# The second half's mean and variance products issued one group later in a two-layer streaming encoder trunk

## The diff under test

The call of `half_sums` for the second half moves from behind group 1 to behind group 2. Group at holds the products of tile k = at with the weight tiles that have joined (`late_tiles(2, 4)`): groups 0 and 1 have 2 pairs of weight and input tile, group 2 has 5, group 3 has 3, group 4 has 8, the others 4. A pair is two matmuls with xh in its own group and one with xl in the next. The spread stays behind group 5. No instruction is added or taken away.

```diff
                 first_pairs(l, name, 0, normed(of, norm, 0), groups,
-                            {1: lambda: half_sums(of, norm, 1), 5: lambda: half_spread(of, norm, 1)})
+                            {2: lambda: half_sums(of, norm, 1), 5: lambda: half_spread(of, norm, 1)})
```

## The program it belongs to

```python
def layer_norm(x, g, b):
    xf = x.astype(jnp.float32)
    mu = xf.mean(-1, keepdims=True)
    var = jnp.square(xf - mu).mean(-1, keepdims=True)
    return ((xf - mu) * lax.rsqrt(var + LN_EPS) * g.astype(jnp.float32)
            + b.astype(jnp.float32)).astype(x.dtype)
...
for l in range(DEPTH):
    x = layer_norm(ALPHA * x + 0.5 * swiglu(x, ffn_w12[l, 0], ffn_w3[l, 0]), ln_g[l, 0], ln_b[l, 0])
    y = hybrid_mixer(x, mix_w_in[l], ...)
    x = layer_norm(ALPHA * x + y, ln_g[l, 1], ln_b[l, 1])
    x = layer_norm(ALPHA * x + memory_cross_attention(x, mem, ...), ln_g[l, 2], ln_b[l, 2])
    x = layer_norm(ALPHA * x + 0.5 * swiglu(x, ffn_w12[l, 1], ffn_w3[l, 1]), ln_g[l, 3], ln_b[l, 3])
```

## Where the time went without the edit

| what | value |
|---|---|
| median of 3 runs | 3099.35 us |
| profiled execution, its own time | 3102.16 us |
| its span in the profile | 3100.3 us |
| PE (matmuls) busy | 3025.0 us, 98% |
| PEld (weight loads) busy | 2533.3 us, 82% |
| DVE (VectorE) busy | 1495.9 us, 48% |
| ACT (ScalarE) busy | 717.2 us, 23% |
| POOL (GpSimd) busy | 1752.4 us, 57% |
| share of the chain that ended last: PE / DVE | 91% / 6% |

### Profiler output for the unedited kernel

How to read it: one execution, slowest core, us unless ns; L and a number is a source line. 1 busy time by engine, 2 the same in 40 slices (tenths; PEclk the granted TensorE clock), 3 DMA queues, 4 the chain that set the end, 5 groups by cost and what they waited for, 6 DMA issues and landing times.

```text
span 3100.3 us, 41585 instructions
## 1 busy us (share of the span) xinstructions
PE 3025.0 (98%) x15344; PEld 2533.3 (82%) x15344; DVE 1495.9 (48%) x2284; ACT 717.2 (23%) x1445; POOL 1752.4 (57%) x992
## 2 busy tenths in 40 slices
PE   8999999999999999999999999999999999999998
PEld 7888886777888978888888888767778888788887
DVE  3332379666537235332243323786665471453313
ACT  1110124422222423110121102244222133231102
POOL 7666663543456745666656665635343558466664
PEclk9999999999999999999999999999999999999999
DMA  4222321211122312222222233212111224122231
GB/s 157 95 101 101 107 93 44 75 62 55 57 94 92 127 67 88 95 96 101 101 90 95 96 107 107 88 43 74 62 55 62 95 82 143 55 95 95 95 102 69
DMA packets 81089, 272.58 MB, mean 88 GB/s; under 512 B 8416, under 2 KB 16864, under 8 KB 80960
## 3 DMA queue, kind: packets, MB, share of 16 engines
q1 hardware_dynamic: 75808, 264.27, 24.6%
q10 hardware_dynamic: 5024, 5.92, 0.6%
q0 software_dynamic: 128, 0.56, 0.0%
HBM read 268.62 MB, written 2.10 MB: 87 GB/s over the span
## 4 chain that ended last, share of the span: by engine, by line
PE 91%; DVE 6%; issue 1%; ACT 1%; DMA 0%; SPq 0%; ACTq 0%; DVEq 0%
PE acc L652 81%; PE aux L652 8%; DVE dc L1940 1%; PE aux L907 0%; DVE lc L1940 0%; DVE xf L2049 0%; DVE xf L1857 0%; PE aux L1146 0%; DVE dc L2083 0%; DVE xl L1773 0%; DVE xf L1854 0%; DVE ml L1773 0%; DMA xf<-in_xT 0%; DVE gt L2045 0%; PE aux L1291 0%
## 5 line engine op out<-in xcount | busy, mean ns | idle before, releaser
L616 POOL TENSOR_TENSOR wl<-raw,wh 128x1024 fp32r<-128x1024 f32 x496 | 1216.7, 2454 | 80.9 <-ACT wh L1363 40.8
L619 POOL TENSOR_SCALAR wh<-raw 128x1024 fp32r<-128x1024 f32 x480 | 528.5, 1101 | 1232.2 <-PE acc L652 845.7
L652 PE MATMUL acc<-xh,wh 128*128 128x512 f32 (+1 forms) x2688 | 1028.4, 387 | 17.2 <-ACT xh L1363 14.5
L652 PE MATMUL acc<-xh,wl 128*128 128x512 f32 (+1 forms) x2688 | 990.5, 373 | 0.0
L652 PE MATMUL acc<-xl,wh 128*128 128x512 f32 (+1 forms) x2688 | 951.4, 373 | 0.0
L652 PEld LDWEIGHTS acc<-xh,wh 128*128 128x128 f32 x2688 | 516.2, 192 | 108.9 <-issue 22.7
L652 PEld LDWEIGHTS acc<-xh,wl 128*128 128x128 f32 x2688 | 516.6, 192 | 82.7 <-issue 5.7
L652 PEld LDWEIGHTS acc<-xl,wh 128*128 128x128 f32 x2688 | 489.5, 191 | 88.3
L1773 DVE TENSOR_TENSOR hl<-tmp,hh 128x512 f32 x88 | 237.9, 2704 | 81.6 <-ACT hh L1363 81.6
L652 PE MATMUL acc<-hh,wl 128*128 128x512 f32 (+1 forms) x704 | 264.6, 376 | 0.0
L652 PE MATMUL acc<-hl,wh 128*128 128x512 f32 (+1 forms) x704 | 264.6, 376 | 0.0
(11 more groups left out here) (300 smaller groups left out, 4022.7 us busy)
## 6 DMA issues: line engine op xcount, KB each, us to landing
raw<-in_stream SPq DMA_DIRECT2D x496, 512.0 KB, 3.2
xf<-in_xT SPq DMA_DIRECT2D x2, 1024.0 KB, 10.1
bias_back<-in_table ACTq DMA_DIRECT2D x2, 1024.0 KB, 8.3
mraw<-in_memT ACTq DMA_DIRECT2D x2, 1024.0 KB, 5.3
out_xT<-xf SPq DMA_DIRECT2D x16, 128.0 KB, 1.7
gate_w<-in_gate_w ACTq DMA_DIRECT2D x2, 512.0 KB, 5.3
sc<-in_ba_w ACTq DMA_DIRECT2D x2, 256.0 KB, 5.6
mask_bits<-in_masks POOLq DMA_DIRECT2D x1, 416.0 KB, 6.9
```

Of the source, the lines that this page charges most:

```text
L616: pool.tensor_tensor(wl[:, s, :], raw[:, s, :], wh[:, s, :].bitcast(F32), ALU.subtract).then_inc(unit_split, 1)
L619: pool.tensor_scalar(wh[:, s, :], raw[:, s, :], 1.0, 0.0, ALU.mult, ALU.add).then_inc(hi_step, 1)
L652: return pe.matmul(out, w, x, start=start, stop=stop, skip_group_check=True)
```

## Forecast, written ahead of the run

Bound by TensorE and, behind each norm, by the VectorE, ScalarE, TensorE chain delivering normed tiles. About 2 us gained less about 1 us for the clock: 1 us faster, 3098.3 us, range 3093 to 3104.

## Timing with the edit

Change in run time: +0.24%.

The changed kernel takes 3107.5 us (median of 12 runs, 3105.17 to 3109.24); the kernel before took 3099.89 us beside it (12 runs). The ratio is 1.0024 with a 95% interval of 1.0015 to 1.0032: slower by 7.6 us, outside the range that was forecast. The profiled execution took 3109.17 us, with a span of 3107.4 us.

A forecast was written before the change was run, and what follows sets the result against it.

The forecast's parts named there:

- VectorE and ScalarE set when TensorE can go on: Behind each norm: the last y_sum, VectorE and ScalarE come no sooner, so TensorE does group 2 early, then waits for tile 4.
- what that gains: At the seven places: 0 to 0.56 us each from doing group 2 early, say 2 us in all.
- The bound of 0.56 us: Layer 0's norm 0: ScalarE ends tile 4's high part at 385.26, group 4 starts at 385.82; at most 0.56 us to gain.
- the clock's term: Before group 4: idle time moves there and the lower clock falls on work that nothing hides, costing about 1 us.
- the half clock of the kernel before: Behind the y_sum gap: TensorE at 0.50 of full clock, said to hide in time it would have waited anyway.
- the strongest way to the other side: Groups from 4 on: about 4 us at half speed, costing 2 us at three or four places, 3106 us.
- the slower outcome: Whole kernel: slower by over 0.2%, given a chance of 0.15.

## Looking back

### Why the prediction was wrong

In what follows, a place is the hand-over behind one of seven norms. It runs from the first half's spread (the products that hand that half's mean and rate to all partitions) to the second half's spread. Between them TensorE does groups 0 to 5 of the next projection, one for each input tile, and the sums' products that were moved.

**Right: VectorE and ScalarE set when TensorE can go on.** The prediction said that doing group 2 early only moves TensorE's wait to the next tile, since neither the last y_sum nor tile 4 comes sooner. The profile after shows it: the waits for y_sum fell from 10.1 us in eight to 0.6 us in one, waits for normed tiles rose from 14.5 us in 5 to 26.7 us in 20, and in layer 0's norm 0 VectorE took the sums 9.54 us behind the first half's spread before and 9.53 after.

**Right in sum: what that gains.** It expected 0 to 0.56 us at each place, about 2 us in all. Over the seven places TensorE started group 4 sooner by 2.9 us in one pair of profiles and by 2.2 in another. In layer 0's norm 0 it was 0.52 us (13.63 us behind the spread before, 13.11 after), in layer 1's almost nothing (13.12 and 13.10). The bound of 0.56 us, read off one place, was too low for norm 1: 0.88 us in both layers (13.60 and 13.61 before, 12.72 and 12.73 after).

**Wrong: the size of the clock's term.** It allowed "about 1 us" for "where the idle time moves to before group 4 and the lower clock then falls on work that nothing hides". This term decided the outcome, and it was about 8.5 us: from the start of group 4 to the second half's spread the seven places took 40.3 us in all in both profiles of the changed kernel, and 31.8 at full clock, with TensorE's waits filled. The kernel before took 33.6 and 31.7 us there in two profiles, 6.7 and 8.6 less than the changed kernel; less the gain above, that leaves the seven places 3.75 and 6.38 us longer. In the kernel before, the wait for y_sum came first and the half clock then lay, in layer 0's norm 0, on groups 2 and 3, which for the most part only fill the time until tile 4 arrives. In the changed kernel group 2 runs at full clock but for its last five products, TensorE stands idle before group 3 (0.79 us) and before group 4 (1.94 us in layer 0, 2.49 in layer 1), and half clock lies on group 4 and what follows, where TensorE's own work sets the time. From group 4 to the second half's spread the same work took 4.53 us before and 5.83 after in layer 0, 5.79 and 6.70 in layer 1, and 4.30 us at full clock. Nor was the half clock of the kernel before hidden, as the prediction said it was: from spread to spread its seven places took 126.75 and 124.17 us in the two profiles, 4.8 and 2.2 us above the 122.0 at full clock.

**The main cause of the 7.6 us is this half clock behind the moved waits.** With spare matmuls in the changed kernel's two waits at each place, and nothing else altered, the clock stayed at 1.00 in the stretches read (norm 0 of both layers), the seven places went from 130.5 us in all to 122.0, and the kernel took 3097.47 us, 10 us less than the changed kernel. The change moved at norms 0 and 3 alone cost 5.6 us; at norms 1 and 2 alone, where the waits are shorter, 1.8 us, which is not clear of zero. The Trainium skill's page "TensorE: Matmul & The Clock Gate" (Part 1) has a clock of two levels, 1.2 and 2.4 GHz, that follows how busy the array has lately been; the trace agrees, with matmuls of 256 columns starting 0.21 us apart behind the wait and 0.12 us apart otherwise.

**Wrong: the chance.** The prediction named this mechanism as the strongest way to the other side, at 3106 us, and gave the slower outcome 0.15. That 3106 is close to the 3107.5 measured is partly luck: it took 2 us at three or four places over a kernel before that lost nothing, while five places lost 0.8 to 2.6 us each against full clock, and the kernel before lost some too. Layer 1's norm 0 had already shown in the kernel before a wait of 2.05 us before group 4, and the granted clock of the stretch behind it was 0.71; the prediction did not weigh that stretch, which tells that a wait there can be followed by half clock.

**Open.** The two pairs of profiles put 3.75 and 6.38 us of the difference at the seven places, against 7.6 us in the medians. The kernels with the change at part of the norms give a third figure: between them, the places left as they were took 124.18 us and the moved ones 132.64, 8.46 more. In all these profiles the rest of the span, apart from the two mixer stages and the start ahead of the first place, is equal within about 0.1 us for each stretch. Those two parts scatter (600.4 to 606.3 us and 602.0 to 604.3 for the mixers of the two layers, 372.2 to 373.4 for the start); whether part of the 7.6 us is made there was not settled.

### What to carry to other kernels

When work is moved into a wait of TensorE and the next operand comes no sooner, the wait turns up again ahead of that operand, and the question is which work runs right behind it. Half clock cost little on groups that wait for data anyway (0.7 us in layer 0's norm 0 of the kernel before) and much more on a backlog (1.5 us there in the changed kernel, 2.4 in layer 1). Look up the granted clock behind every wait of TensorE, in the place where it is and in the place to which it would move. Spare matmuls that fit inside a wait can be cheaper than leaving it empty, where the work behind is a backlog; ahead of the sums in the kernel before they changed nothing (3099.55 us against 3099.8).

### What the runs showed of the hardware

Adding 95 matmuls whose results are thrown away brought the changed kernel from 3107.5 to 3097.47 us; that is still not clearly under the kernel before (3099.8 us beside it). And equal waits did not have equal effects: in one execution of the changed kernel the same wait before group 4, at the same place in two norms of layer 0 (norms 1 and 2), was once followed by half clock and once not. The two rows (the duration of the first matmul behind the wait shows it):

```profile
1011.07 0.58 PE L652 MATMUL acc<-xh,wh 128*128 128x256 f32 x1 [0.92 <-ACT xh L1363]
...
1187.82 0.39 PE L652 MATMUL acc<-xh,wh 128*128 128x256 f32 x1 [0.93 <-ACT xh L1363]
```

The intervals around them took 18.51 and 17.44 us. This was no chance of one execution: in both profiles of the changed kernel, and with the change at norms 1 and 2 alone, all six places behind norm 1 took 18.25 to 19.64 us and all six behind norm 2 17.43 to 17.47, with TensorE's waits alike (0.46 to 0.48 us before group 3, 0.92 to 0.94 before group 4). What tells these places apart, the runs do not show. The kernel before was less steady: with the same wait of 1.7 us for y_sum, layer 0's norm 3 took 18.85 us in one profile and 17.41 in the other. So the cost of a wait of one or two microseconds can't be read off its length: look at the granted clock behind it, at every place and in more than one profile.
